# A last stage spread differently over the engines: GpSimd adds the samples and multiplies by the final weight, tile 1's rows leave TensorE

**Trace summary.** How to read it: one execution, slowest core, us unless ns; L and a number is a source line. 1 busy time by engine, 2 the same in 40 slices (tenths; PEclk the granted TensorE clock), 3 DMA queues, 4 the chain that set the end, 5 groups by cost and what they waited for, 6 DMA issues and landing times.

```text
span 871.5 us, 14885 instructions
## 1 busy us (share of the span) xinstructions
PE 837.3 (96%) x5035; PEld 699.3 (80%) x5035; DVE 686.0 (79%) x942; ACT 465.5 (53%) x556; POOL 77.0 (9%) x71
## 2 busy tenths in 40 slices
PE   7899999999999999999999889999999999999994
PEld 2589999989899999899777457888888888887851
DVE  0681638878798679599438879999989999899888
ACT  4552442343422221642222457888888888888852
POOL 0002000000000000230000001000100001003750
PEclk9889999999999999999999999999999999999998
DMA  9858545445443321123671579988896899999962
GB/s 329 276 166 277 200 126 170 138 151 164 148 152 118 97 80 66 55 74 123 237 251 73 175 275 390 393 313 317 312 400 219 322 398 400 400 399 397 359 196 98
DMA packets 90997, 201.24 MB, mean 231 GB/s; under 512 B 8792, under 2 KB 13400, under 8 KB 90918
## 3 DMA queue, kind: packets, MB, share of 16 engines
q1 hardware_dynamic: 78813, 165.25, 53.8%
q0 software_dynamic: 5136, 18.42, 6.0%
q10 hardware_dynamic: 7003, 16.95, 5.2%
HBM read 182.97 MB, written 18.35 MB: 231 GB/s over the span
## 4 chain that ended last, share of the span: by engine, by line
PE 81%; DVE 9%; DMA 3%; ACT 2%; issue 2%; SPq 1%; ACTq 1%; POOL 0%; POOLq 0%; DVEq 0%
PE ps L806 31%; PE ps L657 12%; PE ps L659 12%; PE ps L658 12%; PE ps L886 3%; DVE w_lo L1592 2%; PE ps L1001 2%; DMA region_a<-in_x_prompt_dram 2%; PE ps L1123 1%; PE ps L685 1%; PE ps L686 1%; PE ps L838 1%; ACT w_hi L1148 1%; DMA region_b<-h_rows,slot_idx 1%; PE ps L1036 1%
## 5 line engine op out<-in xcount | busy, mean ns | idle before, releaser
L1592 DVE TENSOR_TENSOR w_lo<-raw,w_hi 128x1024 fp32r<-128x1024 f32 x202 | 241.5, 1225 | 100.1 <-ACT w_hi L1148 98.3
L1148 ACT ACTIVATE w_hi<-raw 128x1024 fp32r<-128x1024 f32 x202 | 207.9, 1056 | 198.2 <-PE ps L806 150.6
L657 PE MATMUL ps<-w_hi,hT_hi 128*128 128x512 f32 (+1 forms) x512 | 205.6, 401 | 3.6 <-DVE w_lo L1592 1.4
L659 PE MATMUL ps<-w_hi,hT_lo 128*128 128x512 f32 (+1 forms) x512 | 202.1, 395 | 0.0
L658 PE MATMUL ps<-w_lo,hT_hi 128*128 128x512 f32 (+1 forms) x512 | 201.5, 393 | 0.0
L806 PE MATMUL ps<-hT_hi,w_hi 128*128 128x260 f32 x768 | 156.4, 285 | 1.9 <-ACT region_b L1242 1.1
L806 PE MATMUL ps<-hT_lo,w_hi 128*128 128x260 f32 x768 | 155.0, 283 | 0.0
L806 PE MATMUL ps<-hT_hi,w_lo 128*128 128x260 f32 x768 | 154.9, 283 | 0.0
L806 PEld LDWEIGHTS ps<-hT_hi,w_hi 128*128 128x128 f32 x768 | 118.8, 189 | 5.2 <-DVE w_lo L1592 3.9
L806 PEld LDWEIGHTS ps<-hT_lo,w_hi 128*128 128x128 f32 x768 | 119.4, 190 | 0.0
L806 PEld LDWEIGHTS ps<-hT_hi,w_lo 128*128 128x128 f32 x768 | 118.9, 189 | 0.0
(11 more groups left out here) (337 smaller groups left out, 838.6 us busy)
## 6 DMA issues: line engine op xcount, KB each, us to landing
raw<-in_exp_w_dram SPq DMA_DIRECT2D x96, 512.0 KB
region_a<-in_exp_w_dram SPq DMA_DIRECT2D x80, 512.0 KB
raw<-in_w_in_dram SPq DMA_DIRECT2D x48, 512.0 KB
raw<-in_w_ada_dram SPq DMA_DIRECT2D x30, 512.0 KB
expert_rows<-region_b ACTq DMA_DIRECT2D x17, 512.0 KB, 6.3
region_b<-in_exp_w_dram SPq DMA_DIRECT2D x16, 512.0 KB
region_b<-in_w_ada_dram SPq DMA_DIRECT2D x14, 512.0 KB, 8.1
expert_rows<-region_a POOLq DMA_DIRECT2D x8, 512.0 KB, 8.4
```

The source lines that it names most:

```text
L657: pe.matmul(out, pairs[0], moving[0], start=start, stop=False)
L659: return pe.matmul(out, pairs[1], moving[0], start=False, stop=stop)
L1148: act.activation(w_hi[:, split_slot(n), :], place, ACT.Copy).then_inc(hi_done, 1)
L1592: return dve.tensor_tensor(out, whole, first.bitcast(F32), ALU.subtract)
```

**Starting point.**

| | us |
|---|---|
| median of 3 runs | 871.22 (870.71 to 872.97) |
| the profiled execution's own time | 873.34 |
| its span in the trace | 871.5 |
| last TensorE work begins, of 1.88 us | 857.61 |
| last VectorE work begins, of 1.29 us | 867.14 |

**Reference program.**

```python
def _rmsnorm(x, g):
    xf = x.astype(jnp.float32)
    y = xf * lax.rsqrt(jnp.mean(xf * xf, axis=-1, keepdims=True) + EPS)
    return (y * g.astype(jnp.float32)).astype(x.dtype)
...
    for e in range(N_EXPERTS):
        act = jax.nn.silu(hf @ w1[e]) * (hf @ w3[e])
        y = y + (act @ w2[e]) * comb[:, e:e + 1]
...
        x = x + g2 * _moe(h, P['router_g'][l], P['router_g_b'][l], P['router_e'][l],
                          P['router_e_b'][l], P['exp_w1'][l], P['exp_w3'][l], P['exp_w2'][l])
...
    y = _rmsnorm(x, P['final_g'])
```

**Patch.** In the last stage:

- Tile 1's two gathered rows are scaled and summed by ScalarE and VectorE, as tiles 0's and 4's are; TensorE only adds the last expert tile's rows for it. TensorE's order is 0, 4, 1, 2, 3.
- For tiles 0 and 1 VectorE adds the gathered sum to PSUM's before the multiplication by g2, three operations in a row.
- The samples' rows: ScalarE copies PSUM's sums to SBUF, and GpSimd adds, multiplies by g2 and adds the residual.
- The norm of tiles 0, 1 and 4: GpSimd multiplies the rows by the final weight while the norm is still being worked out, and ScalarE scales the product by the inverse. Tiles 2 and 3 are scaled by VectorE in one operation, as before.
- VectorE's list is written out at the end, instead of the pipelined loop.
- In an early stage, two sums of the convolution are ordered by another semaphore (same operations).

```diff
-END_EARLY = (0, 4)
-END_ORDER = (0, 1, 4, 2, 3)
+END_EARLY = (0, 4, 1)
+END_LATE = (2, 3)
+END_NORM = (0, 1, 4, 2, 3)
+END_ORDER = (0, 4, 1, 2, 3)
 END_BANK = (6, 2, 0, 4, 6)
...
             up_weights(4, exp_w3, expert_of(bass.ds(last, 1)), last)
             down_weights(8, None, expert_of(bass.ds(last, 1)), last)
-            for n, i in enumerate(END_ORDER):
-                sp.wait_ge(out_ready, n + 1)
+            for n, i in enumerate(END_NORM):
+                if i in END_LATE:
+                    sp.wait_ge(out_late, n - 2)
+                else:
+                    sp.wait_ge(out_ready, n + 1)
                 dst = y_prompt[0, i * P:(i + 1) * P, :] if i < NP // P else y_sample.rearrange("b t d -> (b t) d")
-                sp.dma_start(dst, x1[0:rows(i), i, :]).then_inc(out_stored, 16)
+                sp.dma_start(dst, x1[0:rows(i), i, :] if i in END_LATE else yg[i][0][0:rows(i), :]).then_inc(out_stored, 16)
         @block.tensor
...
                 n = rows(i)
                 if p == 4:
-                    pe.wait_ge(x2_ready, 1)
+                    pe.wait_ge(bank_read, 1)
                 if i not in END_EARLY:
                     pe.wait_ge(pair_ready[i - 1], 32)
-                    pe.wait_ge(diag_ready, 2 * i)
+                    pe.wait_ge(diag_ready, 2 * END_LATE.index(i) + 2)
                     for k in range(2):
                         for h in range(2):
-                            pe.matmul(ps[0:n, bank + h, :], diag[0:n, 2 * (i - 1) + k, 0:n], yg[i][k][0:n, h * COLS:(h + 1) * COLS], start=(k == 0), stop=False)
+                            pe.matmul(ps[0:n, bank + h, :], diag[0:n, 2 * END_LATE.index(i) + k, 0:n], yg[i][k][0:n, h * COLS:(h + 1) * COLS], start=(k == 0), stop=False)
                 for h in range(2):
                     if i == 0:
                         pe.wait_ge(y_out_done, last + 2 + h)
...
             def scale_first(i):
                 n = rows(i)
-                act.wait_ge(yg_ready[END_EARLY.index(i)][0], 16)
+                act.wait_ge(*((first_pair[0], 16) if i == 0 else (pair_ready[i - 1], 32)))
                 act.activation(yg[i][0][0:n, :], yg[i][0][0:n, :], ACT.Copy, scale=share_part[0:n, 0, i:i + 1]).then_inc(yg_scaled, 1)
             act.wait_ge(lo_done, TURN * last + splits(N_EXP + 4))
             act.wait_ge(slots_ready, 1)
             scale_first(0)
-            for i in range(1, 4):
+            for n, i in enumerate(END_LATE):
                 for k in range(2):
-                    act.activation(diag[:, 2 * (i - 1) + k, :], ident[:, :], ACT.Copy, scale=share_part[:, k, i:i + 1]).then_inc(diag_ready, 1)
+                    act.activation(diag[:, 2 * n + k, :], ident[:, :], ACT.Copy, scale=share_part[:, k, i:i + 1]).then_inc(diag_ready, 1)
             scale_first(4)
             act.wait_ge(quarter_used, TURN * last + splits(N_EXP + 11))
             act.wait_ge(y_stored, 16 * last + 1)
             for h in range(2):
                 act.activation(y_t[:, h * COLS:(h + 1) * COLS], ps[:, 4 + h, :], ACT.Copy).then_inc(y_out_done, 1)
+            scale_first(1)
+            act.wait_ge(rows_summed, 2)
+            act.wait_ge(bank_read, 1)
+            act.activation(split(yg[4][0][0:ND, :]), ps[0:ND, END_BANK[1]:END_BANK[1] + 2, :], ACT.Copy).then_inc(sampled_last, 1)
             act.activation(sums[:, 2, 0:1], sums[:, 1, 0:1], ACT.Sqrt)
-            for p, t in enumerate(END_ORDER):
+            def scaled_out(p):
+                t = END_NORM[p]
                 n = rows(t)
-                act.wait_ge(x2_ready, p + 1)
+                act.wait_ge(gain_ready, p + 1)
+                act.wait_ge(inverse_ready, p + 1)
+                act.activation(yg[t][0][0:n, :], yg[t][0][0:n, :], ACT.Copy, scale=sums[0:n, 3, NTILE + t:NTILE + t + 1]).then_inc(out_ready, 1)
+            for p, t in enumerate(END_NORM):
+                n = rows(t)
+                act.wait_ge(*((sampled_x2, 1) if t == 4 else (x2_ready, p + 1 - (p > 2))))
                 act.activation(sq_row[0:n, :], x1[0:n, t, :], ACT.Square, accum_out=sums[0:n, 0, NTILE + t:NTILE + t + 1]).then_inc(ssq_ready, 1)
                 act.wait_ge(ms_ready, 3 + NTILE + p)
                 act.activation(sums[0:n, 2, NTILE + t:NTILE + t + 1], sums[0:n, 1, NTILE + t:NTILE + t + 1], ACT.Sqrt).then_inc(root_ready, 1)
+                if 1 <= p <= 3:
+                    scaled_out(p - 1)
             act.wait_ge(out_stored, 16 * (3 + 6 + NTILE))
...
                     pool.wait_ge(lo_done, TURN * last + splits(N_EXP + 3))
                     pool.sem_inc(gather_free, 1)
                 for k in range(2):
-                    ready = yg_ready[END_EARLY.index(i)][k] if i in END_EARLY else pair_ready[i - 1]
+                    ready = first_pair[k] if i == 0 else pair_ready[i - 1]
                     pool.indirect_dma_start(yg[i][k][0:n, :], None, y_dram, bass.IndirectOffsetOnAxis(ap=slot_i[0:n, k, i:i + 1], axis=0)).then_inc(ready, 16)
+            pool.wait_ge(sampled_last, 1)
+            y, last_y = yg[4][1][0:ND, :], yg[4][0][0:ND, :]
+            pool.tensor_tensor(y, y, last_y, ALU.add).then_inc(pool_chain, 1)
+            pool.wait_ge(pool_chain, 9)
+            pool.tensor_tensor(y, y, g2_dec[0:ND, :], ALU.mult).then_inc(pool_chain, 1)
+            pool.wait_ge(pool_chain, 10)
+            pool.tensor_tensor(x1[0:ND, 4, :], x1[0:ND, 4, :], y, ALU.add).then_inc(sampled_x2, 1)
+            for p, t in enumerate(END_NORM[0:3]):
+                pool.wait_ge(*((sampled_x2, 1) if t == 4 else (x2_ready, p + 1)))
+                pool.tensor_tensor(yg[t][0][0:rows(t), :], x1[0:rows(t), t, :], bvec[0:rows(t), FG, :], ALU.mult).then_inc(gain_ready, 1)
         @block.vector
...
                     short_conv(q - 44)
             dve.wait_ge(conv_ready, 1)
-            dve.tensor_tensor(tmp_b[:, 0:NT], va[:, 0, :], va[:, 1, :], ALU.add).then_inc(pair_summed, 1)
-            dve.tensor_tensor(tmp_a[:, 0:NT], va[:, 2, :], va[:, 3, :], ALU.add).then_inc(pair_summed, 1)
-            dve.wait_ge(pair_summed, 2)
-            dve.tensor_tensor(tmp_b[:, 0:NT], tmp_b[:, 0:NT], tmp_a[:, 0:NT], ALU.add).then_inc(va_summed, 1)
+            dve.tensor_tensor(tmp_b[:, 0:NT], va[:, 0, :], va[:, 1, :], ALU.add)
+            link(dve.tensor_tensor(tmp_a[:, 0:NT], va[:, 2, :], va[:, 3, :], ALU.add))
+            dve.tensor_tensor(tmp_b[:, 0:NT], tmp_b[:, 0:NT], tmp_a[:, 0:NT], ALU.add).then_inc(conv_ready, 1)
             dve.wait_ge(mix_done, 1)
             for c in range(KW):
                 s = dve.tensor_tensor(split(va[:, c, :]), split(va[:, c, :]), halves(0), ALU.subtract)
...
                 link(dve.scalar_tensor_tensor(root, out, ms, out, ALU.mult, ALU.mult))
                 link(dve.tensor_scalar(root, root, -0.5, 1.5, ALU.mult, ALU.add))
-                link(dve.tensor_tensor(out, out, root, ALU.mult))
+                link(dve.tensor_tensor(out, out, root, ALU.mult), signal, value)
                 return out
...
             dve.wait_ge(gate_spread, 16)
-            for e, i in enumerate(END_EARLY):
-                n = rows(i)
+            def early_sum(i):
+                e, n = END_EARLY.index(i), rows(i)
                 dve.wait_ge(yg_scaled, e + 1)
-                dve.wait_ge(yg_ready[e][1], 16)
+                if i == 0:
+                    dve.wait_ge(first_pair[1], 16)
                 y = yg[i][1][0:n, :]
-                g2 = bvec[0:n, G2, :] if i < NP // P else g2_dec[0:ND, :]
-                link(dve.scalar_tensor_tensor(y, y, share_part[0:n, 1, i:i + 1], yg[i][0][0:n, :], ALU.mult, ALU.add))
-                link(dve.tensor_tensor(y, y, g2, ALU.mult))
-                link(dve.tensor_tensor(x1[0:n, i, :], x1[0:n, i, :], y, ALU.add))
-            for p in range(NTILE + 2):
-                if p < NTILE:
-                    i, bank = END_ORDER[p], END_BANK[p]
-                    n = rows(i)
-                    y = yg[i][0][0:n, :]
-                    dve.wait_ge(rows_summed, p + 1)
-                    g2 = bvec[0:n, G2, :] if i < NP // P else g2_dec[0:ND, :]
-                    link(dve.tensor_tensor(split(y), ps[0:n, bank:bank + 2, :], split(g2), ALU.mult))
-                    dve.tensor_tensor(x1[0:n, i, :], x1[0:n, i, :], y, ALU.add).then_inc(x2_ready, 1)
-                if 1 <= p <= NTILE:
-                    i = END_ORDER[p - 1]
-                    row_means(i, NTILE + i, 2 * NTILE + p, 2 + NTILE + p)
-                if p >= 2:
-                    t = END_ORDER[p - 2]
-                    r = row_rsqrt(t, NTILE + t, 3 + NTILE + p - 2)
-                    dve.scalar_tensor_tensor(x1[0:rows(t), t, :], x1[0:rows(t), t, :], r, bvec[0:rows(t), FG, :], ALU.mult, ALU.mult).then_inc(out_ready, 1)
+                ins = dve.scalar_tensor_tensor(y, y, share_part[0:n, 1, i:i + 1], yg[i][0][0:n, :], ALU.mult, ALU.add)
+                link(ins)
+            def add_rows(i):
+                p = END_ORDER.index(i)
+                bank = END_BANK[p]
```

(53 more changed lines are left out.)

**Effect.** New time over old: 1.0086, so slower.

| us | before | after |
|---|---|---|
| median (lowest to highest), 4 runs each | 870.97 (868.69 to 872.97) | 879.6 (876.68 to 879.9) |
| the profiled execution: own time / span | 873.34 / 871.5 | 876.68 / 874.9 |
| last stage: ScalarE's copies of the last product begin | 838.80 | 834.67 |
| last VectorE operation ends | 868.43 | 871.85 |
| length of the stage, the difference of the two | 29.63 | 37.18 |

The change makes the kernel slower: ratio 1.0086, 95% interval 1.0067 to 1.0105. The profiled execution of after is the fastest of its four and reached the last stage 4.1 us earlier than that of before, a difference older than the stage. So stages are compared here from their own start: 7.55 us longer, near the 8.6 us between the medians.

A forecast was written before the change was run, and what follows sets the result against it. The prediction took GpSimd's chain, then ScalarE and VectorE, to bound the end: 857.5 + 10.7 = 868.2 us for the last multiplication, against 868.43 before. It forecast 871.2 us for the kernel, range 869.0 to 874.0.

The forecast's parts named there:

- TensorE would end some 4 us earlier: Last stage, TensorE: without tile 1's eight share matmuls (3.4 to 3.7 us) it may end near 855.3 us, against 859.5.
- this wouldn't reach the end by itself: Last stage: TensorE's 4 us are given back on GpSimd, because the new order ties tile 3's sum to a longer chain.
- GpSimd's chain: Last stage: from about 844.3 us GpSimd does five 1024-column operations up to tile 1's product, 2.6 us each, until 857.5 us.
- the path runs through GpSimd's products, ScalarE's scaling and then tile 3's sum: Last stage: after GpSimd's 857.5 us, scaling, squares, means and tiles 2's and 3's work add 10.7 us, ending at 868.2.
- GpSimd starts some 5.5 us into the stage and takes 2.6 us for each operation: Last stage, GpSimd: begins about 844.3 us, after ScalarE scales tile 1 and copies the samples' sums; five operations at 2.6 us.
- the sum: Last stage's end: GpSimd's 857.5 us plus 10.7 us of later work gives 868.2 us, against 868.43 before.
- the slow case: Beside busy VectorE, GpSimd takes 3.85 us per 1024 columns: product 863.5, kernel near 877; chance of over 0.3% slower 0.23.
- at 2.0 us for each GpSimd operation: Last stage, GpSimd: were an operation 2.0 us instead of 2.6, the kernel's time would be near 870 us.

**Why the prediction was wrong: VectorE was priced as if GpSimd left it alone.**

The cause of the slowdown: in these runs, while GpSimd runs an operation on two tensors, a VectorE operation that reads two tensors from SBUF stands still, however narrow it is. In the kernel after, five VectorE operations on the chain of work that ended last took 10.8 us beyond their usual lengths; a product of one column took 4.42 us instead of 0.22. Six GpSimd multiplications that nobody waits for, added to the kernel before, stretched six such operations by 8.2 us and made the kernel 8.0 us slower (879.27 against 871.25 us). With GpSimd's operations cut to 16 columns, and the other columns' work left out, the kernel after took 869.31 us, and its last stage 27.26 us. The 37.18 us of the kernel after less 10.8 make 26.4; two waits for ScalarE, 0.38 and 0.57 us, that only the run with 16 columns has make up the rest of the 27.26. So the difference between these two runs is the standstill. The Trainium skill, in "GPSIMD Engine Reference", section "8. Key points", says that GpSimd shares its SBUF interfaces with VectorE and contends with VectorE's instructions of two SBUF inputs. The trace agrees, and shows the contention to be a standstill to the end of the running operation, for one column as for 1024.

GpSimd's lateness was a second limit, hidden behind the first. In a run of the same kernel with GpSimd's six operations cut to 16 columns and delayed by fills (writes of zeros, which read nothing), no VectorE operation was stretched, but ScalarE waited 5.76 us for GpSimd's first product; the kernel took 875.39 us and the stage 32.94. The fills made tile 1's product 1.8 us later than in the kernel after; without that the stage would take an estimated 31.1 us, 1.5 more than before. By this estimate lateness alone explains 1.5 of the 7.55 us by which the change lengthened the stage, and a VectorE that ran freely beside a GpSimd as late wouldn't have brought a gain either.

Point by point:

- That TensorE would end some 4 us earlier: right in kind. Its last group began 3.2 us earlier in the stage (15.65 instead of 18.81 us).
- That this wouldn't reach the end by itself: right, but not for the reason given, GpSimd's chain. With tile 1's rows taken from TensorE and GpSimd left without work the kernel took 872.09 us, no different from before, since VectorE was then busy without a gap. Before, VectorE was nearly as full: it waited only 0.15 us for TensorE's last group.
- That the path runs through GpSimd's products, ScalarE's scaling and then tile 3's sum: seen only in the run with the fills, where GpSimd's work held no VectorE operation. There the time from tile 1's product (861.45 us) to VectorE's end (871.78 us) was 10.3 us; the forecast had 10.7. In the kernel after itself no piece of the last chain is GpSimd's: the products lay ready 5 to 6 us before ScalarE came.
- That GpSimd starts some 5.5 us into the stage and takes 2.6 us for each operation: the start was right (5.5 us), the price too low. The samples' three operations took 3.20 us each, the products of tiles 0 and 1 3.33 and 2.33 us, the longer ones because GpSimd stands in its turn behind VectorE. The five took 15.4 us, where 13.0 were counted.
- The failed step: the sum took VectorE's operations at the lengths of before (1.2 us for 1024 columns, 0.2 us for one) and let a busy neighbour lengthen GpSimd's operations alone, even in the slow case, whose 877 us counted longer GpSimd operations and none of VectorE's. That was the missing 10.8 us, and the measured 879.6 us lie beyond even the slow case.
- Slips of the working, none of which bears on the miss: 844.3 plus five times 2.6 is 857.3 us, not 857.5; TensorE's end at 855.3 us is 4.2 us before 859.5, though the matmuls named for it take 3.4 to 3.7; and at 2.0 us for each GpSimd operation the same sum ends 3.4 us before the last multiplication of before, which gives about 867.8 us, not 870.

The trace of before had shown it. This is its timeline in an earlier stage, GpSimd and then VectorE, where one operation of VectorE, begun inside GpSimd's, takes 2.33 us and ends (386.59 us) about one normal length after GpSimd's first pair (385.51 us), and the next one of the same line, after GpSimd's last, takes 1.21 us:

```profile
382.22 3.29 POOL L1497 TENSOR_TENSOR hT_lo<-region_b,hT_hi 128x520 fp32r<-128x520 f32 x2 [21.26 <-ACT hT_hi L1293]
385.80 3.69 POOL L1497 TENSOR_TENSOR hT_lo<-region_b,hT_hi 128x520 fp32r<-128x520 f32 x2 [0.29 <-ACT hT_hi L1293]
...
384.26 2.33 DVE L1592 TENSOR_TENSOR w_lo<-raw,w_hi 128x1024 fp32r<-128x1024 f32 x1
...
389.97 1.21 DVE L1592 TENSOR_TENSOR w_lo<-raw,w_hi 128x1024 fp32r<-128x1024 f32 x1
```

The forecast had read GpSimd's minimum, median and maximum of that line (1.29, 1.43 and 1.96 us) and didn't ask who paid on the other side.

**What to carry to other kernels.**

Before work is moved from a busy VectorE to GpSimd, look in the trace for a stretch where both already work on two SBUF tensors, and read both engines' maxima, not their medians: where they exclude each other the move frees VectorE of 1.2 us and can hold it for 2 to 4. A GpSimd operation of 1024 columns is best placed where VectorE idles, or has an operand in PSUM (1.22 us for 1024 columns, as before) or a single tensor (seen for one column only); these ran on unhindered here. No run here has a wide GpSimd operation that reads only one tensor. An engine off the critical chain, with nobody waiting for it, can still lengthen that chain.

**What the runs showed of the hardware that was not expected.**

- The width of the held operation doesn't matter. A VectorE product of 128x1 took 4.42 us instead of 0.22, through the rest of one GpSimd operation and the whole of the next, which followed without a gap. The one after that followed without a gap too, and there VectorE got its turn; what decides this isn't shown.
- GpSimd stands too: an addition of 8x16 took 1.07 us beside a VectorE operation of two SBUF tensors and 0.21 us elsewhere; one of 1024 columns took 2.33 us beside a standing VectorE and 3.20 us when VectorE was first.
- Fills of 128x1024 on GpSimd, about 0.99 us each, stretched no VectorE operation: one that ran beside them took 1.27 us.
